# A decoder step on one core: first modulation tables by feature quarters inside the first projection, last norm by token quarters

## The edit

Tables 0 and 1 are now stored as eight units, two (shift and scale) for each quarter of the features, and loaded in turn with the four units of the first projection: two table units, one projection unit, four times. The projection's units have places 4 to 7, of which 6 and 7 lie in the room of the ninth expert slot; the table units take places 0 to 3 twice. TensorE sums the two table units of quarter q + 1 behind the first chunk of quarter q of the projection and turns them in the middle of the second; ScalarE and VectorE build gain and shift of two chunks at a time. Six of eight output blocks, not four, run chunk by chunk. The mean of squares is packed in four row groups and spread by a second matmul. x is loaded in two halves from a layout with its chunks together. The first value projection stands ahead of the transposes. In the last norm the sums of squares land as four groups of 80 tokens on 32 partitions each, root and reciprocal are taken on 80 columns, and four matmuls spread the result in PSUM; ScalarE multiplies the last residual by the norm's weight and VectorE by the reciprocal, two chunks at a time. GpSimd has no part in it any more.

```diff
-FRONT = [(name, j) for name, units in (("ada0", 4), ("ada1", 4), ("xbc", 4), ("ada2", 4), ("v", 2), ("ada3", 4), ("z", 2),
-                                       ("ada4", 4), ("u", 2), ("ada5", 4), ("out", 4)) for j in range(units)]
+QUARTERS = 4
+EARLY = [unit for q in range(QUARTERS) for unit in (("ada01", 2 * q), ("ada01", 2 * q + 1), ("xbc", q))]
+FRONT = EARLY + [(name, j) for name, units in (("ada2", 4), ("v", 2), ("ada3", 4), ("z", 2),
+                                               ("ada4", 4), ("u", 2), ("ada5", 4), ("out", 4)) for j in range(units)]
+FRONT_AT = {unit: u for u, unit in enumerate(FRONT)}
+PLACE = [{"xbc": (4, 5, 6, 7), "ada01": (0, 1, 2, 3) * 2}[m][j] for m, j in EARLY] + [u % FS for u in range(len(EARLY), len(FRONT))]
+TURN = [j + (2 * QUARTERS if m == "xbc" else 0) for m, j in EARLY] + list(range(len(EARLY), len(FRONT)))
...
-XBC = (3, 4, 5, 6, 7, 0, 1, 2)
-XB = ((4, 0), (5, 1), (4, 0))
+XBC = (3, 4, 5, 6, 7, 2, 0, 1)
+OUTER = 6
+XB = ((4, 0), (5, 1), (6, 0))
...
-POOL_Y = 3
+TOKENS = T // 4
...
-            sp.dma_start(xT, d["xT"].rearrange("(c p) t -> p c t", p=P)).then_inc(ld_x, 16)
+            sp.dma_start(xT[:, 0:KC // 2], d["xT"][:, 0:KC // 2]).then_inc(ld_x, 16)
+            sp.dma_start(xT[:, KC // 2:], d["xT"][:, KC // 2:]).then_inc(ld_first, 16)
             sp.dma_start(vec[:, 0:VECF], d["vec"][:, 0:VECF]).then_inc(ld_first, 16)
             sp.dma_start(con[:, 0:CONF], d["con"][:, 0:CONF]).then_inc(ld_first, 16)
             def load_front(u):
-                if u >= FS:
-                    sp.wait_ge(front_used, u - FS + 1)
-                sp.dma_start(front[:, u % FS, :], w_front[u]).then_inc(front_landed[u % FS], 16)
+                before = [w for w in range(u) if PLACE[w] == PLACE[u]]
+                if before:
+                    sp.wait_ge(front_used, TURN[before[-1]] + 1)
+                sp.dma_start(front_place(PLACE[u]), w_front[u]).then_inc(front_landed[PLACE[u]], 16)
...
-                if u == FIRST["xbc"] - 1:
+                if u == len(EARLY) - 1:
                     sp.dma_start(vec[:, VECF:VECA], d["vec"][:, VECF:VECA]).then_inc(ld_vec, 16)
-                if u == FIRST["xbc"] + 1:
-                    sp.dma_start(con[:, CONF:], d["con"][:, CONF:]).then_inc(ld_con, 16)
-                if u == FIRST["ada2"]:
+                    sp.dma_start(con[:, CONF:], d["con"][:, CONF:]).then_inc(ld_vec, 16)
+                    sp.dma_start(vec[:, VECA:], d["vec"][:, VECA:]).then_inc(ld_late, 16)
+                if u == FIRST["v"] + 1:
+                    sp.wait_ge(front_used, len(EARLY))
                     sp.dma_start(row, d["row"].broadcast_to([P, ROWW])).then_inc(ld_late, 16)
-                    sp.dma_start(vec[:, VECA:], d["vec"][:, VECA:]).then_inc(ld_late, 16)
-                if u == FIRST["v"]:
                     sp.dma_start(s0T, d["s0T"]).then_inc(ld_s0, 16)
...
-            def mean_square(bank):
+            def square_part(k):
+                g = 32 * (k % 4)
+                return mm(ps[g:g + 32, 4, 0:T], cn("ones", P, 32), sq[:, k, :], k < 4, k >= 4)
+            def early_sums(q, s):
+                u = FRONT_AT["ada01", 2 * q + s]
+                landed(u)
+                if q and s == 0:
+                    pe.wait_ge(adat_ready, q)
                 for k in range(KC):
-                    last = mm(ps[:, bank, 0:T], cn("ones"), sq[:, k, :], k == 0, k == KC - 1)
-                last.then_inc(meansq, 1)
+                    g = 32 * (k % 4)
+                    last = mm(ps[g:g + 32, 0, s * 256:(s + 1) * 256], csil[:, k, :], unit(u, KC)[:, k, :], k < 4, k >= 4)
+                last.then_inc(front_used, 1)
+            def early_turn(q):
+                pe.wait_ge(adat_ready, q + 1)
+                for c in range(4):
+                    last = mm(ps[:, 1, q * P + 32 * c:q * P + 32 * (c + 1)], adat[:, q % 2, c * P:(c + 1) * P], cn("gather32"))
+                last.then_inc(ada_tr, 1)
...
+            for k in range(4):
+                square_part(k)
+            pe.wait_ge(x_sq, 2)
+            pe.wait_ge(x1_sq, 1)
+            for k in range(4, KC):
+                last = square_part(k)
+            last.then_inc(meansq, 1)
+            pe.wait_ge(c_ready, 1)
+            early_sums(0, 0)
+            pe.wait_ge(var_ready, 1)
+            mm(ps[:, 5, 0:T], cn("ones"), hT[:, KC - 1, :]).then_inc(meansq, 1)
+            keep_warm(2, 2)
+            early_sums(0, 1)
+            keep_warm(2, 1)
+            early_turn(0)
+            keep_warm(2, 3)
...
             for k in range(KC):
                 if k % 2 == 0:
-                    landed(FIRST["xbc"] + k // 2)
+                    landed(FRONT_AT["xbc", k // 2])
                 pe.wait_ge(hp_ready, k + 1)
-                pe.wait_ge(hs_ready, k // 4 + 1)
-                for i in range(4):
+                pe.wait_ge(hs_ready, k // 2 + 1)
+                for i in range(OUTER):
+                    if i == OUTER // 2 and k % 2 == 1 and k < KC - 1:
+                        early_turn(k // 2 + 1)
                     last = xbc(i, k)
                     if k == KC - 1:
                         last.then_inc(xbc_mm, 1)
-            for i in range(4, KC):
+                if k % 2 == 0 and k < KC - 2:
+                    for s in range(2):
+                        early_sums(k // 2 + 1, s)
+            for i in range(OUTER, KC):
                 for k in range(KC):
                     last = xbc(i, k)
                     if i == KC - 1 and k % 2 == 1 and k < KC - 1:
                         last.then_inc(front_used, 1)
                 last.then_inc(xbc_mm, 1)
...
+            pe.wait_ge(xbc_line, OUTER)
+            project("v", 0, VB[0])
             pe.wait_ge(xbc_ready, KC)
             for t, (t0, n) in enumerate(TILES):
                 x_bank, b_bank = XB[t]
-                if t == 2:
-                    keep_warm(6, 3)
-                    pe.wait_ge(xb_tok, 1)
                 for m in range(4):
                     pe.transpose(ps[0:n, x_bank, m * P:(m + 1) * P], xbcT[:, m, t0:t0 + n], cn("ident"))
+                if t == 2:
+                    pe.wait_ge(xb_tok, 1)
                 for g in range(G):
                     last = pe.transpose(ps[0:n, b_bank, g * P:(g + 1) * P], xbcT[:, 4 + g, t0:t0 + n], cn("ident"))
                 last.then_inc(xb_tr, 1)
...
-                for m in range(4, KC):
+                for m in range(KC):
                     pe.wait_ge(f_sq, 4 * r + m // 2 + 1)
-                    last = mm(ps[:, 0, 0:T], cn("ones"), y_sq[:, m, :], False, m == KC - 1)
+                    for g in range(4):
+                        last = mm(ps[32 * g:32 * g + 32, 0, 0:TOKENS], cn("ones", P, 32), y_sq[:, m, g * TOKENS:(g + 1) * TOKENS],
+                                  m == 0, m == KC - 1)
+                last.then_inc(meansq, 1)
+                pe.wait_ge(rstd_ready, r + 1)
+                for g in range(4):
+                    one = cn("ident")[:, 32 * g:32 * g + 1].to_broadcast([P, P])
+                    last = mm(ps[:, 1, g * TOKENS:(g + 1) * TOKENS], one, rstd[:, 0:TOKENS])
                 last.then_inc(meansq, 1)
             nf = PASSES
...
             A(csil[:, :, 0:9], vc("c", KC), ACT.Silu).then_inc(c_ready, 1)
-            root(1, rstd)
+            act.wait_ge(ld_first, 48)
+            A(sq[:, 6:8, :], xT[:, 6:8, :], ACT.Square).then_inc(x1_sq, 1)
+            act.wait_ge(meansq, 1)
+            A(hT[:, KC - 1, :], ps[:, 4, 0:T], ACT.Copy).then_inc(var_ready, 1)
+            act.wait_ge(meansq, 2)
+            A(rstd, ps[:, 5, 0:T], ACT.Sqrt, bias=eps, scale=1.0 / (32 * D)).then_inc(root_ready, 1)
+            def copy_early(q):
+                act.wait_ge(front_used, 2 * q + 2)
+                if q >= 2:
+                    act.wait_ge(ada_tr, q - 1)
+                A(adat[:, q % 2, :], ps[:, 0, :], ACT.Copy).then_inc(adat_ready, 1)
...
+            for q in range(QUARTERS):
+                copy_early(q)
+                modulate(q)
...
+            def gained(q):
+                for m in range(q, q + 2):
+                    last = A(y_fin[:, m, :], xT[:, m, :], ACT.Copy, scale=vc("g_final")[:, m:m + 1])
+                last.then_inc(y_gained, 1)
...
             squares(0)
-            act.wait_ge(yfin_pool, 1)
-            act.dma_start(yT[:, 0:POOL_Y], y_fin[:, 0:POOL_Y]).then_inc(st_y, 16)
+            gained(4)
+            gained(6)
+            for q in (2, 6):
+                act.wait_ge(yfin, q // 2 + 1)
+                act.dma_start(yT[:, q:q + 2], y_fin[:, q:q + 2]).then_inc(st_y, 16)
...
+            def normed(q):
+                m = slice(2 * q, 2 * q + 2)
+                tt(hT[:, m], xT[:, m], wide(rstd, 1, 2), ALU.mult).then_inc(xn_ready, 1)
...
+            def early_rows(q):
+                m = slice(2 * q, 2 * q + 2)
+                dve.wait_ge(ada_tr, q + 1)
+                tt(ada[:, 0:2, m], ps[:, 1, q * P:(q + 1) * P].rearrange("p (s k b) -> p s k b", s=2, k=2)[:, :, :, 0:9],
```

(97 more changed lines are left out.)

87 lines of the change are left out of this document (33 added, 54 removed).

## The computation

```python
def rmsnorm(x, g):
    r = x * lax.rsqrt(jnp.mean(x * x, axis=-1, keepdims=True) + EPS)
    return r * g

def layer(x, c, ssm0, conv0, lp):          # 256 prompt tokens + 8 sequences of 8 sample tokens, D = 1024
    ada = (jax.nn.silu(c) @ lp['w_ada'] + lp['b_ada'])[:, None, :]
    sh_m, sc_m, gt_m, sh_f, sc_f, gt_f = jnp.split(ada, 6, axis=-1)
    h = rmsnorm(x, lp['g_mix']) * (1.0 + sc_m) + sh_m
    mix, ssm_new, conv_new, v_rows = parallel_mixers(h, ssm0, conv0, lp)   # h @ w_in: u, v, z, xbc, dt; conv; SSD; gMLP
    x = x + gt_m * mix
    h = rmsnorm(x, lp['g_ffn']) * (1.0 + sc_f) + sh_f
    x = x + gt_f * moe(h, lp)              # top 4 of 32 experts, SwiGLU
    return x, ssm_new, conv_new, v_rows
...
y = rmsnorm(x, g_final)
```

## The kernel as it stood

| | before |
|---|---|
| median of 3 runs | 1170.99 us (1170.7 to 1172.1) |
| the profiled execution, its own time | 1172.09 us |
| its span in the trace | 1170.0 us |
| TensorE matmul busy | 1105.3 us (94%) |
| VectorE, ScalarE, GpSimd busy | 294.3, 154.0, 35.7 us |
| DMA over the span | 452.69 MB, mean 387 GB/s |
| chain of waits, by engine | TensorE 68%, DMA 28%, ScalarE 2%, VectorE 1% |

### Its profile

One profiled execution on the slowest core, in us unless ns is written; L12 is line 12 of the kernel. 1 busy time (PEld: TensorE's weight loads), 2 busy tenths in 40 slices (PEclk: granted clock), 3 DMA queues, 4 the chain that ended last, 5 costly groups with the idle time before them and its releaser, 6 DMA issues.

```text
span 1170.0 us, 15747 instructions
## 1 busy us (share of the span) xinstructions
PE 1105.3 (94%) x6581; PEld 517.2 (44%) x6582; DVE 294.3 (25%) x687; ACT 154.0 (13%) x265; POOL 35.7 (3%) x46
## 2 busy tenths in 40 slices
PE   6999999999999999998989998989999989899995
PEld 2656546734444343424343434343434343435543
DVE  3335432522121221303121212112122121212234
ACT  1442233211010110101010101010101010101012
POOL 0030203000000000000000000000000000000001
PEclk9999999999999999999999999999999999999998
DMA  9583697779999999999999999999999999999992
GB/s 377 241 322 132 231 379 306 302 315 388 429 427 427 427 427 426 427 427 427 426 427 427 428 429 429 430 427 429 428 430 429 427 429 428 430 427 420 427 420 94
DMA packets 40167, 452.69 MB, mean 387 GB/s; under 512 B 5232, under 2 KB 7664, under 8 KB 8752
## 3 DMA queue, kind: packets, MB, share of 16 engines
q1 hardware_dynamic: 38672, 451.30, 91.8%
q10 hardware_dynamic: 1440, 0.60, 0.2%
HBM read 447.98 MB, written 3.91 MB: 386 GB/s over the span
## 4 chain that ended last, share of the span: by engine, by line
PE 68%; DMA 28%; ACT 2%; DVE 1%; issue 1%; SPq 0%; DVEq 0%
PE ps L716 67%; DMA arena<-in_w_exp 25%; DMA arena<-in_w_front 2%; ACT arena L1550 1%; DVE arena L1644 1%; DMA arena<-in_xT 1%; PE ps L1208 1%; SPq L572 0%; PE ps L988 0%; DVE arena L2077 0%; DVE arena L2080 0%; PE ps L755 0%; DVE arena L1989 0%; PE ps L990 0%; ACT arena L1573 0%
## 5 line engine op out<-in xcount | busy, mean ns | idle before, releaser
L716 PE MATMUL ps<-arena 128*64 128x512 f32 (+10 forms) x6304 | 1070.7, 513 | 51.4 <-DMA arena<-in_w_exp 33.1
L716 PEld LDWEIGHTS ps<-arena 128*64 128x64 f32 (+4 forms) x6304 | 486.6, 145 | 625.6 <-issue 554.1
L1550 ACT ACTIVATE arena<-ps 128x1024 f32<-128x1024 f32 x45 | 45.9, 1023 | 508.6 <-PE ps L716 508.6
L2009 DVE TENSOR_SCALAR arena<-ps 128x1024 f32<-128x1024 f32 x15 | 18.3, 1223 | 264.3 <-PE ps L716 264.3
L1644 DVE TENSOR_TENSOR arena<-arena,ps 128x320 f32<-128x320 f32 (+2 forms) x128 | 59.0, 466 | 74.7 <-PE ps L716 69.4
L1644 DVE TENSOR_TENSOR arena<-arena 128x1024 f32<-128x1024 f32 (+12 forms) x96 | 63.1, 678 | 57.2 <-ACT arena L1558 16.8
L2017 DVE TENSOR_SCALAR arena<-ps 128x1024 f32<-128x1024 f32 x15 | 18.4, 1225 | 187.6 <-PE ps L716 187.6
L1558 ACT ACTIVATE arena<-arena 128x1024 f32<-128x1024 f32 x16 | 16.9, 1057 | 248.6 <-DVE arena L2009 228.8
L2002 DVE COPY arena<-arena 128x64 f32 (+3 forms) x32 | 5.0, 194 | 124.3 <-PE ps L716 124.3
L2278 POOL TENSOR_SCALAR arena<-arena 128x320 f32<-128x320 f32 x3 | 3.2, 1085 | 948.3 <-DVE arena L1644 948.3
L1995 DVE TENSOR_SCALAR arena<-arena 128x64 f32<-128x64 f32 (+3 forms) x96 | 22.9, 307 | 0.0
(11 more groups left out here) (153 smaller groups left out, 185.1 us busy)
## 6 DMA issues: line engine op xcount, KB each, us to landing
arena<-in_w_exp SPq DMA_DIRECT2D x178, 2048.0 KB, 23.3
arena<-in_w_front SPq DMA_DIRECT2D x38, 1024.0 KB, 10.1
arena<-in_w_exp SPq DMA_DIRECT2D x28, 1024.0 KB, 24.0
arena<-in_s0T SPq DMA_DIRECT2D x1, 2048.0 KB, 13.7
out_ssmsT<-arena SPq DMA_DIRECT2D x4, 512.0 KB, 4.0
arena<-in_xT SPq DMA_DIRECT2D x1, 1280.0 KB, 6.3
arena<-in_vec SPq DMA_DIRECT2D x1, 898.0 KB, 18.8
out_yT<-arena SPq DMA_DIRECT2D x2, 320.0 KB, 3.7
```

Source lines behind the costliest of these rows:

```text
L716: return pe.matmul(o, l, r, start=start, stop=stop, skip_group_check=True)
L1550: A(moe[name].rearrange("p (a b) -> p a b", a=2), ps[:, bank:bank + 2, :], ACT.Copy).then_inc(done, 1)
L2009: V.tensor_scalar(halves("g"), blocks(0), LIMIT, None, ALU.min).then_inc(g_ready, 1)
```

## Measured

Run time went down by 0.73%.

The changed kernel took 1163.22 us (median of 4 runs, 1162.49 to 1163.81) beside 1170.85 us for the kernel before; the ratio is 0.9927, 95% interval 0.9914 to 0.9940. It is faster by 7.6 us by the medians (7.0 to 10.1 us by the interval of the ratio), in the direction that was forecast, but by less than half of the 17 us and outside the range of 1149.5 to 1160. The profiled execution was the longest of the four.

A forecast was written before the change was run, and what follows sets the result against it. The opening was taken as bound by landings and waits in series, the expert stream by DMA at 427 GB/s. About 15 us in front and 2.5 at the end summed to 17.4, taken as 17: 1154 us, range 1149.5 to 1160.

The forecast's parts named there:

- the size of the opening's gain: Opening, before the expert stream: earlier projection start less inserted work, plus vanished waits behind it, saves about 15 us.
- The start of the projection: Opening: first projection starts at about 15.3 us instead of 31.96, as copy, turn, gains and modulation end near 15; 16.7 saved.
- The inserted work: Inside the first projection: six table units, about 1.1 us each, and their turns cost 7 us back.
- Behind the projection: After the first projection: reloaded table unit in time, 1.9 us saved; first value projection fills the step-size wait, 3.3 saved.
- The clock: First projection: TensorE granted half its clock after only short work in its first 15 us; 34 us become 68.
- its other side: Strongest rival: half clock through the projection gives 1188 us; slower by over 0.2% had chance 0.03.
- The step from the opening to the end: Expert stream: begins when TensorE frees the first expert slots, so time saved before it should arrive in full.
- The last norm: End of kernel: root and reciprocal 0.9 us not 2.7, spreading adds 0.6, products about 3.4, sums 0.5 shorter; about 2.5 saved.

## Review

### Why the prediction was wrong in size and right in direction

The forecast was 17 us faster: 15 in the opening, 2.5 in the last norm, a little taken off. The change made the kernel 7.6 us faster (1170.85 to 1163.22 us; 8.4 in a second measurement, 1171.28 to 1162.92). The main mechanism held; the sizes of four of its terms did not.

**The main cause of the gain** is that TensorE starts the first projection of the layer at 17.8 us instead of 31.96, because it needs only one quarter of the two modulation tables, 2 MB of weights instead of 8, to begin. The other three quarters come between its chunks and take 9.0 of the 14.1 us back, so that the projection ends 5.2 us earlier, and the waits behind it are filled. With both tables taken first again and the rest of the change kept, the kernel took 1167.93 us, 4.7 more. In the trace the last down product of the experts starts 6.3 us earlier (1136.94 beside 1143.21), and the last norm gives another 1.7 (25.1 us from there to the end instead of 26.8); a second trace of the same kernel has 7.2 and 2.2. With the old last norm and the new opening the kernel took 1167.4 us, 4.6 us (2.8 to 6.2) under the kernel before, so the larger part is made in the opening in the timed runs too.

**The step that failed is the size of the opening's gain, 15 us, of which the trace shows 6.3 at the last down product.** Four of its terms are off:

- *The start of the projection.* It was put at 15.3 us, as if copy, turn, gains and modulation ended when the first projection unit lands. They follow one another behind the second table unit: its sums end at 14.87, copy 0.6, turn about 1.1, VectorE's rows and gain until 17.05, ScalarE's modulation until 17.6. VectorE would not have been ready sooner either: its reciprocal over 320 elements ends at 15.76 and the first normed chunks at 16.62. The projection starts at 17.82, 2.5 us late (16.64 to 18.20 in five more traces with the same opening). Three microseconds of short dependent steps had no place in the sum.
- *The inserted work.* Six table sums at 1.1 us each and the turns were put at 7 us in all. A round of two chunks lasts 9.41 us, of which twelve matmuls of 0.533 take 6.4; three rounds carry 9.0 us of other work. Doing sums and turns twice added 1.73 and 0.90 us a round, 7.9 in all, and 7.1 us to the timed runs: that much of the 9 is the work itself, on the path as far as the runs can tell, and the rest, 1.1, is lost where one kind of work follows the other. The sums cost less than was put down (5.2 us for six, not 6.6); the turns, which the 7 left 0.4 us for, cost 2.7. A turn (the four matmuls that bring a quarter's sums onto the partitions of the features) has only 32 columns in each float32 matmul, but eight weight loads of 128 columns, and doing it twice added 0.90 us of load time to the round. The Trainium skill, "TensorE: Matmul & The Clock Gate", section "LDWEIGHTS (loading the stationary operand)", gives about P / 1.2 ns for P columns; by that, an estimate, eight loads take 0.85 us, and the trace agrees with 0.90.
- *Behind the projection.* Two waits, 1.9 us for a reloaded table unit and 3.3 us for the step-size chain, were to vanish. They did, but there was less to save than the 5.2 us of the sum: the milestone behind both (value projection and transposes done, 78.7 beside 86.8 us) gains 2.9 us on the end of the projection. In the kernel before, TensorE waits only 0.76 us for the table unit at 72.25; 1.9 us is what this wait and one of 1.16 us for a front unit, at 175.06, come to together. And of the 3.3 us only 1.2 were waits (0.50 before 78.00, 0.67 before 79.94); three filler matmuls, which only keep TensorE busy and which the change leaves out, took 1.5, and the rest was small matmuls, which stay. Waits and fillers make 3.4. A new wait of 0.44 us goes off that: the constants of each row are loaded only when the projection has ended and land at 67.65, and TensorE has work until 67.25. With the value projection put back behind the transposes the kernel took 1164.97 us, 1.8 us more (2.6 by the ratios), so its place ahead is worth about that, not 3.3.
- *The clock.* The forecast had a fallen clock only as its other side, through the whole projection, and there it stayed at 1.00. It fell elsewhere: with the value projection moved ahead and the fillers left out, transposes, a turn and the short decay matmuls stand in one row from 76 to 82 us, and behind them TensorE is granted half its clock, from 81.1 to 87.9 us in one execution (3.4 us of work lost) and from about 81.6 to 85 in another (1.7). With three filler matmuls (1.3 us) put back among the transposes it did not fall, and neither did it there with the value projection put back. The traced execution with fillers was 2 us shorter, but the median of five runs, 1162.87 us, was the same. The fall is a cost of 1.7 to 3.4 us in the opening, not the main part of the 8.7 us that are missing there.

About 1.4 us comes back by 200 us, mostly since that wait for a front unit at 175.06 is gone: TensorE is idle for 0.74 us instead of 1.9 between 124 and 180 us. So in the trace: 16.7 - 2.5 at the start, - 9.0 inserted, + 2.9 behind, - 3.4 for the clock, + 1.4 gives 6.1, where 6.3 was measured.

**What held.** The step from the opening to the end held. Time saved in the opening reaches the end nearly unchanged: the lead is 6.5 us at 200 us and 6.3 at the last down product, though the DMA engines then run at 427 GB/s throughout and TensorE waits for them; and with the inserted work doubled the opening was 8.2 us later and the timed runs 7.1 us longer. The expert stream starts when TensorE frees its first slots. Once it has started, landings hold the projection nowhere (TensorE busy 48.00 of 48 us from 16 to 64). Taking both tables first, with the rest of the change kept, gave 1167.93 us, so taking them by quarters is worth about 5 us of the 7.6. In the traced execution of that kernel the projection ended 8.9 us later (70.21 beside 61.34), but 8.2 us of half clock around its start cost 4.1 of these; the 4.8 left, an estimate, are the order. How much half clock the timed runs had stays open.

**The last norm** was forecast at 2.5 and measures 1.7 us in the trace. Root and reciprocal on 80 elements took 0.98 us (0.9 forecast) and the four products 3.01 (3.4), but the spreading took 1.44 us (0.6): eight loads of 128 columns again, 1.22 us of loads for matmuls of 80 columns. From the last product to the end it takes 5.3 us instead of 4.65. In the timed runs old and new last norm differ by 4 us, 2 more than in the traces. The old one's trace happened to have 1.7 us more of half clock in the opening, and its four runs had a mean granted clock of 0.982 to 0.986, where nine runs of the changed kernel had 0.983 to 0.991 and five of these, measured together, took 1162.43 us at 0.991 and 1164.19 at 0.984. So part of the 4 us may be the clock, and the figure for the last norm stays uncertain.

### What to carry to other kernels

When the first large product waits for all of its tables, splitting them so that the first chunk needs only a quarter moves its start by the landings saved, but what is then put between its chunks is paid in full on an engine that no longer waits: count it from its weight loads and from what is lost where one kind of work follows the other, not from columns alone. Add up the short dependent steps behind the last landing one by one; here four of them made 3 us. And work that is moved forward to fill a wait leaves short matmuls in one row where it stood, so look at the granted clock there.

### What the runs showed of the hardware

- TensorE's clock fell to half without any idle time just before it: busy 2.00 of 2 us in every stretch from 76 to 90 us, with transposes, a turn and matmuls of 8 to 64 columns ahead of the fall at 81.1 us. Five traces with this row of instructions have the fall, 2.5 to 3.6 us after the decay matmuls begin, and three with a projection or three fillers of 256 columns in between do not. In the kernel with the old last norm another fall, near 68 us, followed a stretch in which TensorE was busy for 0.12 of 2 us. The Trainium skill, "TensorE: Matmul & The Clock Gate", section "HAM oscillation — how this bites in real kernels", puts the fall down to waits between bursts. For the fall near 68 us the trace agrees in that a wait stands before it; for the one at 81.1 us it differs.
- In three traces with a wait of 1.32, 1.40 and 1.88 us for the row constants the clock fell soon after it, and the 32 matmuls behind the longest took 11.78 us; in four with 0.44 to 0.62 us it did not, and they took 8.56. No run changed that wait alone, so that it is the cause is likely and not shown.
- The place of the fall behind the decay matmuls was the same in two executions of one kernel (81.1 and 81.6 us), its length was not: 6.8 and about 3.4 us. One profile alone would have put twice the price on it, and the gain of 2 us that one trace of the kernel with fillers shows was not in its median.
- Four float32 matmuls of 32 columns took 0.90 us with 128-column weights, when twelve of 320 columns took 6.4: at ten times the columns, a matmul took 2.4 times as long.
